# A hybrid decoder layer on eight cores: positions loaded ahead of x, the first angle tables moved by ScalarE's queue, two weight slabs issued behind GpSimd's squares

### Which function is being tuned?

```python
def reference(x, positions, g_mix, w_in, ...):
    cos, sin = rope_tables(positions, 32)         # 16 angles for each position
    for l in range(DEPTH):                        # DEPTH = 1
        h = rmsnorm(x, g_mix[l])
        p = h @ w_in[l]
        q_sb, k_sb, v_sb, c_q, c_kv, k_rope = jnp.split(p, split_at, axis=-1)
        o_sb = stick_breaking_attention(q_sb, k_sb, v_sb)
        q = rmsnorm(c_q, g_cq[l]) @ w_uq[l]       # q_nope, q_rope
        q_rope = apply_rope(q_rope, cos_h, sin_h)
        kv = rmsnorm(c_kv, g_ckv[l]) @ w_ukv[l]   # k_nope, v_mla
        k_rope = apply_rope(k_rope, cos, sin)
        o_mla = mla_attention(q_nope, q_rope, k_nope, k_rope, v_mla)
        o = jnp.concatenate([rmsnorm(o_sb, g_sb_out[l]), rmsnorm(o_mla, g_mla_out[l])], axis=-1)
        x = x + o @ w_out[l]
        u = causal_depthwise_conv(rmsnorm(x, g_ffn[l]) @ w_up[l], conv_w[l], conv_b[l])
        gate, val = u[..., :D_FF], u[..., D_FF:]
        x = x + (jax.nn.silu(gate) * val) @ w_down[l]
    return rmsnorm(x, g_final)
```

### Which lines change?

The positions of both sequences are loaded ahead of x on SyncE's queue. For sequence 0 the steps "tabs", "tabx" and "tabload" of chunk 0 are issued from ScalarE's queue, in ScalarE's order, with the same waits; all later ones stay on SyncE. In stage -1 the lags of these steps become 5, 11, 13 and 15 quanta in place of 7, 20, 27 and 32. The loads of slabs 7 and 8 (the value weights, n = 0 and 1 in the loop) are placed behind the last of the squares of chunk 0's latents.

```diff
@@ dense_stage, k == -1 @@
-            dn.later(7, "tab", 0)
-            dn.later(20, "tabs", 0)
-            dn.later(27, "tabx", 0)
-            dn.later(32, "tabload", 0)
+            dn.later(5, "tab", 0)
+            dn.later(11, "tabs", 0)
+            dn.later(13, "tabx", 0)
+            dn.later(15, "tabload", 0)
@@ placing of the weight loads @@
                 where = ends[0] if ends else end
+                if n < 2:
+                    where = base.index(("csq", 0, 2))
             after.setdefault(where, []).append(("wload", n + NSLOT, key))
@@ new helpers, with the bodies that sync_program had @@
+        def table_store(eng, b):
+            eng.wait_ge(d_tab, 3 * b + 3)
+            eng.wait_ge(a_tab, 2 * b + 2)
+            for i, src in enumerate((t_cos, t_sin, t_neg)):
+                eng.dma_start(out=tab_d[b, i].rearrange("f (g t) -> g f t", g=G), in_=src[0:G * 16, :]).then_inc(st_tab, 16)
+        def table_rows(eng, k):
+            b, c = ORD[k]
+            eng.wait_ge(st_tab, 48 * (b + 1))
...
+            eng.dma_start(out=full_rows[0], in_=part[0].to_broadcast([8, 16, 512])).then_inc(x_tab[k], 16)
+            eng.dma_start(out=half_rows[1, 0], in_=part[2].to_broadcast([4, 16, 512])).then_inc(x_tab[k], 16)
+            eng.dma_start(out=half_rows[1, 1], in_=part[1].to_broadcast([4, 16, 512])).then_inc(x_tab[k], 16)
+        def table_in(eng, k):
+            b, c = ORD[k]
+            eng.wait_ge(x_tab[k], 48)
...
+            eng.dma_start(out=tabs[:, :, :], in_=tabf_d[b, c]).then_inc(l_tab, 16)
@@ scalar_program @@
+                elif kind == "tabs" and step[1] == 0:
+                    table_store(act, 0)
+                elif kind == "tabx" and step[1] == 0:
+                    table_rows(act, 0)
+                elif kind == "tabload" and step[1] == 0:
+                    table_in(act, 0)
@@ sync_program @@
-            x_held(0)
-
             for b in range(NSEQ):
                 sp.dma_start(out=t_pos[b][0:G * 16, :].bitcast(I32),
                              in_=pos_d[b].rearrange("(g t) -> g t", g=G).unsqueeze(1).to_broadcast([G, 16, 256])).then_inc(k_pos, 16)
+            x_held(0)
...
-                if kind == "tabs":
-                    b = step[1]
...
+                if kind == "tabs" and step[1] > 0:
+                    table_store(sp, step[1])
+                elif kind == "tabx" and step[1] > 0:
+                    table_rows(sp, step[1])
...
-                elif kind == "tabload":
-                    table_in(step[1])
+                elif kind == "tabload" and step[1] > 0:
+                    table_in(sp, step[1])
```

More of the change, by code:

```diff
@@ L1218, in sq_room @@
                 is_full(eng, sq_user[step])
+        def table_store(eng, b):
[6 more added lines that the diff above has]
+            eng.wait_ge(st_tab, 48 * (b + 1))
+            full_rows = tabf_d[b, c].rearrange("(q f) w t -> w q f t", f=16)
+            half_rows = tabf_d[b, c].rearrange("(r s f) w t -> w s r f t", f=16, s=2)
+            part = [tab_d[b, i, :, 512 * c:512 * c + 512].unsqueeze(0) for i in range(3)]
+            eng.dma_start(out=full_rows[0], in_=part[0].to_broadcast([8, 16, 512])).then_inc(x_tab[k], 16)
[4 more added lines that the diff above has]
+            eng.wait_ge(x_tab[k], 48)
+            if k > 0:
+                is_taken(eng, ("qr", k - 1, 3))
+                is_taken(eng, ("qr", k - 1, 1))
+            eng.dma_start(out=tabs[:, :, :], in_=tabf_d[b, c]).then_inc(l_tab, 16)
         def evict(eng, copy, step, st):
```

### What does the profiler show before the change?

One profiled execution on the slowest core, in us unless ns is written; L12 is line 12 of the kernel. 1 busy time (PEld: TensorE's weight loads), 2 busy tenths in 40 slices (PEclk: granted clock), 3 DMA queues, 4 the chain that ended last, 5 costly groups with the idle time before them and its releaser, 6 DMA issues.

```text
span 2654.1 us, 52704 instructions; the slowest of 8 cores (2637.1 to 2654.1 us)
## 1 busy us (share of the span) xinstructions
PE 2282.6 (86%) x10728; PEld 1021.4 (38%) x10728; DVE 1464.5 (55%) x2372; ACT 1880.2 (71%) x3644; POOL 735.7 (28%) x568
## 2 busy tenths in 40 slices
PE   3479878898989989999887898898898979899787
PEld 1134333443434434444333443344343433344333
DVE  2245545564674555665565555546477468633664
ACT  1157579676878888987477367867687969899463
POOL 2021135420342202342135303432044114320242
PEclk9679999998999999999999999999899989999899
DMA  8775889855434454434733654354543333331332
GB/s 169 213 220 162 192 203 230 226 193 178 136 125 162 143 173 131 131 129 160 215 129 120 202 182 154 114 177 138 179 138 111 109 124 100 111 109 67 120 126 81
DMA packets 179882, 403.53 MB, mean 152 GB/s; under 512 B 21120, under 2 KB 105600, under 8 KB 179584
## 3 DMA queue, kind: packets, MB, share of 16 engines
q1 hardware_dynamic: 172528, 374.47, 43.7%
q0 software_dynamic: 7056, 25.69, 6.1%
HBM read 350.80 MB, written 79.17 MB: 162 GB/s over the span
## 4 chain that ended last, share of the span: by engine, by line
PE 59%; DVE 12%; ACT 11%; issue 9%; DMA 6%; POOL 1%; SPq 1%; DVEq 1%; ACTq 1%; POOLq 0%
PE pb L1110 36%; PE pb L1172 7%; PE pb L1138 4%; PE pb L1135 4%; PE pb L1151 4%; PE pb L1158 3%; DVE yb L1547 3%; ACT yb L1339 3%; DVE yb L1548 2%; ACT eb L1352 2%; DMA wb<-wsl 1%; ACT eb L1348 1%; DMA wsl<-wb 1%; DVE x L1569 1%; ACT a_sb L1262 1%
## 5 line engine op out<-in xcount | busy, mean ns | idle before, releaser
L1110 PE MATMUL pb<-hb,wsl 128*128 128x512 bf16 x3696 | 930.2, 389 | 152.5 <-DVE yb L1548 68.8
L1369 DVE TENSOR_TENSOR lks<-lks,sp_sb 128x512 bf16<-128x512 bf16 (+2 forms) x576 | 306.0, 535 | 554.1 <-PE pb L1158 485.1
L1110 PEld LDWEIGHTS pb<-hb,wsl 128*128 128x128 bf16 x3696 | 353.4, 99 | 595.8 <-issue 257.0
L1278 ACT ACTIVATE a_sb<-pb 128x512 bf16<-128x512 f32 (+2 forms) x576 | 332.3, 577 | 199.0 <-PE pb L1158 181.0
L1172 PE MATMUL pb<-a_sb,vq 128*128 128x512 bf16 (+3 forms) x1280 | 432.6, 353 | 10.3 <-DVE ob L1416 3.8
L1547 DVE SCALAR_TENSOR_TENSOR yb<-pb,cf_sb,yb 128x511 f32<-128x511 f32 x352 | 263.5, 748 | 235.9 <-ACT yb L1339 216.3
L1258 ACT ACTIVATE e_sb<-pb 128x512 f32<-128x512 f32 (+2 forms) x576 | 329.2, 572 | 74.3 <-PE pb L1142 61.9
L1110 PE MATMUL pb<-gt,wsl 128*128 128x512 bf16 x1408 | 355.6, 385 | 23.6 <-POOL gt L1589 14.5
L1589 POOL TENSOR_TENSOR yb<-yb 128x512 f32<-128x512 f32 x176 | 239.9, 1363 | 466.3 <-DVE yb L1369 387.8
L1271 ACT ACTIVATE sp_sb<-e_sb 128x512 bf16<-128x512 f32 (+2 forms) x576 | 348.7, 605 | 6.3 <-DVE lks L1369 3.6
L1262 ACT ACTIVATE a_sb<-pb 128x512 bf16<-128x512 f32 (+2 forms) x576 | 300.3, 585 | 39.6 <-PE pb L1142 22.6
(11 more groups left out here) (94 smaller groups left out, 2316.4 us busy)
## 6 DMA issues: line engine op xcount, KB each, us to landing
wsl<-wb SPq DMA_DIRECT2D x340, 512.0 KB, 3.7
xr<-x SPq DMA_DIRECT2D x72, 512.0 KB, 4.9
wsl<-w_all POOLq DMA_DIRECT2D x46, 512.0 KB, 9.8
wb<-wsl SPq DMA_DIRECT2D x46, 512.0 KB, 9.9
out<-x SPq DMA_DIRECT2D x32, 512.0 KB, 2.8
vq<-v_s SPq DMA_DIRECT2D x80, 192.0 KB, 3.0
vq<-v_m SPq DMA_DIRECT2D x80, 192.0 KB, 2.7
kq<-k_s SPq DMA_DIRECT2D x80, 128.0 KB, 2.6
```

Of the source, the lines that this page charges most:

```text
L1110: ins = pe.matmul(p[:, :], lhsT=lhs, rhs=rhs, start=(i == 0), stop=(i == n - 1), skip_group_check=True)
L1278: act.activation(out=a_sb[p.no % 5][:, 0:nn], in_=ps[:, 0:nn], func=AF.Exp).then_inc(free[at["cc", p.no][0]])
```

### What were the times without the change?

| what | value |
|---|---|
| median of 3 runs | 2650.32 us (2647.91 to 2733.09) |
| the profiled execution's own time | 2655.63 us |
| its span, slowest core (6) | 2654.1 us; cores 2637.1 to 2654.1 |
| TensorE busy | 2282.6 us (86%) |
| ScalarE busy | 1880.2 us (71%) |
| VectorE busy | 1464.5 us (55%) |
| GpSimd busy | 735.7 us (28%) |
| chain that ended last | PE 59%, DVE 12%, ACT 11%, issue 9%, DMA 6% |

### Did it help?

New time over old: 1.005, so close to no change.

| what | before | after |
|---|---|---|
| ratio, after to before, with 95% interval | | 1.005 (1.0028 to 1.0071) |
| lowest of 16 runs | 2647.70 us | 2659.62 us |
| the profiled execution's own time | 2655.63 us | 2660.86 us |
| spans of the 8 cores | 2637.1 to 2654.1 us | 2647.7 to 2659.3 us |
| TensorE busy on the slowest core | 2282.6 us | 2269.2 us |

The ratio, like the ratios and medians of the experiments, is taken over the runs in which neither die of four cores was over 1% longer than the other at a lower clock. The change made the kernel slower by half a per cent, some 13 us, where 25 us less were forecast. Busy times hardly moved, so the difference is waiting. The page's slices show that it lies at the start: TensorE is busy 2, 5, 6 and 8 tenths of the first four slices, against 3, 4, 7 and 9 before, and the rest of the row is nearly the same.

What follows compares the result with a forecast made beforehand. It took TensorE's waits in the first 125 of 2654 us as what the change acts on: 35 us for the tables, less 1 for x and 9 for queueing, gave 25 us carried to the end: 2625 us, likely 2608 to 2645.

Steps and rivals of the forecast that it cites:

- x was to come 1 us later: At the start, x is issued 1.4 us later behind the positions; 1 us taken off the gain.
- The 35 us wait for the tables: TensorE's longest early wait, 35.1 us at the first rotary use, goes nearly whole; counted as 35 us.
- Spread and load of the tables: In the table chain, both keep their 17.05 and 15.50 us, with some 5 us for stores; tables there near 86 us.
- the angles, hoped for near 41 us: With the positions ahead of x, VectorE starts the angles near 41 us, behind its first copy, instead of 49.13.
- 9 us for queueing: Traffic now draining in the idle stretch meets the first attention's stores and loads; 9 us taken off the gain.
- The prediction's way to the other side: Spread lands near 80 us, ScalarE's queue holds norms and query evictions, TensorE stops by banks, tables gain nothing: 2656 us.
- The 9.1 us wait for the squares: TensorE's early wait for GpSimd's squares, held until 57.11 us behind a weight issue, goes; counted 0 us.
- counted 0 for this part: Slabs behind the squares: the weight issue still waits for the same slab copy, so TensorE waits for the slab; 0 us.
- within 2%: Whole kernel: time changes by no more than 2% either way, chance 0.97.
- the stages behind: After the start, later stages are unchanged, so the 25 us gained are carried to the end.

### Why was the prediction wrong?

**The main cause.** The kernel became 0.5% slower (ratio 1.005, 1.0028 to 1.0071) because the position loads, put in front of x in the same queue, made x land 19 us later: ScalarE's first square of x started at 37.9 us instead of 18.9 (median of the cores), and the first attention matmul at 143.6 us instead of 132.8. With only the positions moved ahead the kernel was slower by 0.41% (0.19 to 0.64%) and attention started at 144.3 us; with the whole change but the positions put back behind x the ratio was 0.9999 (0.9986 to 1.0012) and attention started at 133.9 us. So 9.7 of the 10.8 us come from the positions' place.

**The step that failed most: x was to come 1 us later.** The prediction took the delay from the issue, 1.4 us. The issue did move by that much, from 1.97 to 3.46 us. But in the same microseconds GpSimd's queue issues ten reads of weights, seven of them between 1.55 and 5.44 us, and x then waits longer in the engines: its four loads took 19.3 us from issue to landing before (median, slowest core), 34.0 us after the change, and 7.9 us with the positions ahead but the weight reads held (core 5). TensorE's wait for the squares of x, 28.1 us before and passed over in the prediction, became 47.1 us. The DMA rows of the first 16 us show what the queues moved (packets, MB, share of the 16 engines; q0 carries the weights, q1 the positions, x and the rest of SyncE's queue). Before the change, and then after it:

```profile
q0 software_dynamic: 307, 1.15, 48.9%
q1 hardware_dynamic: 568, 1.36, 34.9%
```

```profile
q0 software_dynamic: 379, 1.42, 59.7%
q1 hardware_dynamic: 554, 0.79, 20.6%
```

SyncE's queue moved nearly as many packets, but 0.79 MB instead of 1.36, as the positions, 256 packets of 1 KB, were in front of x, whose packets have 4 KB. That the weights are the other half of the cause was shown by holding them until the positions had landed: the positions were still ahead of x, but the first square started at 12.7 us and the kernel was 0.2% faster than the kernel before (ratio 0.9980, 0.9970 to 0.9991). And with the positions on ScalarE's queue beside x, the first square started at 22.3 us. The Trainium skill, page "DMA: Bandwidth & Descriptors", section "Queues, rings and completion order", states that each DMA engine takes turns between the queue rows that have work, a packet at a time. By that, x loses when something stands before it in its own row, and less when the same bytes are in another row; the two runs with the positions ahead on SyncE's and on ScalarE's queue (37.9 and 22.3 us) agree. The packets from 3.4 to 20 us point the same way: the weights' queue moved 447 before and 530 after the change, SyncE's 450 and 431, but with 1.57 and 0.86 MB.

**The 35 us wait for the tables was to go nearly whole, and to stay gone.** The wait did go (35.1 us before, none for the tables after), and the first use of the tables came 9.5 us earlier in spite of the late x. Spread and load of the tables, kept at 17.05 and 15.50 us in the sum, took 23.55 and 5.7 us, which is near in total; the tables were not there near 86 us because the angles, hoped for near 41 us, began at 59.60, behind x. But little of it was slack that could be taken out. With the positions behind x and the tables early, the tables were used 19 us earlier than before (101.4 against 120.1 us), and attention still started at 133.9 us, against 132.8. From the first use of the tables to the first attention matmul it took 12.7 us before, and 32.5 us then. Those 20 us had been hidden in the table wait. SyncE works through its queue in order, and the rotary key's store, which the first attention waits for, stands behind weight reloads, the second sequence's tables and the value stores. On the slowest core the key was ready at 104.2 us and was stored at 120.09, 16 us later, where before it was stored at once, at 126.11; the stores then took 8 us to drain where they had taken 2.5. A wait of 22.1 us for bf16 copies of weights, 6.6 at most before, had set SyncE's queue back by 10 us already at 88.8 us. TensorE met all this as a new wait, 18.3 us for the first keys. The prediction had put down 9 us for queueing; it measured 20. With the value slabs also back ahead of the squares, and ScalarE's spread and load issued later, attention started at 126.7 us: tables used 27.6 us earlier bought 6.1 us.

**ScalarE's queue as the place of the danger.** The prediction's way to the other side was that ScalarE would stand in its queue and hold up the norms. It did stand, 34.9 us, and TensorE waited 9.2 us for a norm. But that did not set the time: with the spread and the load issued later, ScalarE's first norm began at 62.3 us instead of 91.8, the norm wait was gone, and the time stayed (ratio 1.0013, 0.9992 to 1.0034) with attention starting at 132.1 us. It was a wait ahead of another wait. The prediction had the right direction among its rivals for a wrong reason, and it did not have x.

**The 9.1 us wait for the squares, and the slabs.** The prediction took the squares to be held by a weight issue that ended at 57.64 us. The timeline of before has another end at the same moment: VectorE's last copies of the latents, which had stood behind the angles.

```profile
55.74 1.89 DVE L1441 COPY gt<-pb 128x512 f32<-128x512 f32 x3
...
57.66 4.74 POOL L1589 TENSOR_TENSOR sq<-gt 128x1024 bf16<-128x1024 f32 x3
```

After the full change the squares' wait was gone and TensorE waited 9.7 us for slabs. With the slabs moved behind the squares and the positions behind x, TensorE still waited 6.4 us for the squares, and 10.1 us for the slabs, now issued at 59.9 us instead of 53.4 and 57.1. There most of the 9.1 us stayed and the slabs came on top: 16.5 us of waits for the two, where the prediction counted 0 for this part. Of two kernels that differ in the slabs' place alone, the one with the slabs ahead of the squares started attention 5.3 us earlier, and its runs have a median of 2647.3 us against 2655.3. So this term was mis-sized: the slabs' place cost some 8 us there.

**What held.** The tables' chain was read rightly as the longest wait of the start, the change was within 2%, and the stages behind carried the start's difference to the end: 10.8 us later at the first attention matmul, some 13 us in the time.

**What stays open.** Why 256 small rows cost 19 us is not fully shown. In the run that held the weight reads, the DMA engines were busy for 47.3% from 3.4 to 6 us, when SyncE's queue moved 267 small packets among 284, and for 102.3% with x from 8 to 12 us. If only half of the 16 engines carried the positions, each of them had 32 rows, every one in turn with a weight packet; after the change the packets of the two queues took 0.38 and 0.13 us on average, so this would be some 16 us (an estimate, from the packets and shares of 3.4 to 20 us). The traces do not name the engine of a packet. Whether the 20 us between tables and attention are set by the order of SyncE's queue or by the bytes that must be moved by then was not separated either. In the kernel with the spread and load issued later the share of the DMA engines was 1.03 (times of packets overlap) from 90 to 105 us and 0.86 from 105 to 120, against 0.93 and 0.75 before, which fits either. A kernel with attention's stores on another queue was not tried.

### What carries over to other kernels?

In the first microseconds, where many large reads are issued at once, price a reordering by what gets in front of the critical load, not by the time of the issue: x was issued 1.5 us later and first used 19 us later here, and holding the less urgent weight reads for some 6 us, with the positions still ahead, took 5 us off the time of before. Move one part at a time: with x and the value slabs left in their places, the early tables started attention 6.1 us earlier, and the slabs' move alone took 5.3 us of that back. A long wait that overlaps an in-order queue full of other waits isn't worth its length; before it is counted, look at what that queue does during it, as it will stand there afterwards.

### What did the runs show of the hardware?

Two position loads of 128 KB each, in rows of 1 KB, were issued from 1.96 us on, behind two loads of constants of 304 KB together. In the run that held the weight reads for them they had landed only by 7.1 to 8.2 us (the start of GpSimd's first read, all eight cores). From 3.4 to 6 us SyncE's queue moved 0.33 MB with the DMA engines busy for 47.3%; from 8 to 12 us, with x alone in 4 KB packets, it moved 1.18 MB at 102.3%. So the small rows ran at some 125 GB/s, x at some 294.

With weight reads of 4 KB packets beside it, SyncE's queue kept about the number of its packets and not its bytes: 450 packets and 1.57 MB from 3.4 to 20 us with x in front, 431 packets and 0.86 MB with the positions in front.
